# A hybrid decoder layer on eight cores: small vectors loaded first, the first weight block taken by token halves, and the final scaling in two parts

## What was changed

The small vectors (gains and gate tables) are loaded by the first issue of SyncE's queue instead of the second of ScalarE's. ScalarE splits the heads of both stripes before it scales x, and waits for the small vectors only between the two. For block 0 TensorE runs all three passes of both stripes on the first 448 tokens and then on the second 448; VectorE makes the low part of block 0 in two halves to match. ScalarE takes `value_rows(1)` ahead of a table load and the logarithm. The last scaling is done by VectorE in two parts of four blocks, the first stored by SyncE's queue and the second by ScalarE's; before, VectorE did two parts of three blocks and GpSimd one of two.

```diff
--- before.py
+++ after.py
@@ -242,8 +242,8 @@
         pt_done, pt_made, pt_odd, pv_done, spv_done, ao_made = (
             sem(n) for n in ("pt_done", "pt_made", "pt_odd", "pv_done", "spv_done", "ao_made"))
         ab_made, silu_made, s_made = sem("ab_made"), sem("silu_made"), sem("s_made")
-        x4_made, x4_sq, x4_sum, x4g_made, ss4_done, rb4_made, y_made, y_end_made = (
-            sem(n) for n in ("x4_made", "x4_sq", "x4_sum", "x4g_made", "ss4_done", "rb4_made", "y_made", "y_end_made"))
+        x4_made, x4_sq, x4_sum, x4g_made, ss4_done, rb4_made, y_made = (
+            sem(n) for n in ("x4_made", "x4_sq", "x4_sum", "x4g_made", "ss4_done", "rb4_made", "y_made"))
         block = ctx.enter_context(nc.Block())
 
         def high(m):
@@ -271,6 +271,7 @@
                     sp.dma_start(*unit(n, slice(MIDDLE if n < 2 else 0, KB))).then_inc(raw_in[n % NSLOT], 16)
                     loaded[0] += 1
 
+            sp.dma_start(small[:, :], t["small"]).then_inc(small_in, 16)
             sp.dma_start(xp[:, 0, 0:HC], t["x_before"][:, 0, 0:HC]).then_inc(first_in, 16)
             sp.dma_start(xp[:, 0, HC:PRE], t["x_before"][:, 0, HC:PRE]).then_inc(xp_in[0], 16)
             for k in range(1, KB):
@@ -321,7 +322,7 @@
             sp.wait_ge(mv_evac, 4)
             sp.dma_start(t["mem_v"], vnat[:, :, :]).then_inc(stored, 16)
             load_upto(UNITS - 1)
-            for n, (a, b) in enumerate(Y_PARTS[0:2]):
+            for n, (a, b) in enumerate(Y_PARTS[0:1]):
                 sp.wait_ge(y_made, n + 1)
                 sp.dma_start(t["y"][:, a:b, :], y_out_tile[:, a:b, :]).then_inc(stored, 16)
             sp.wait_ge(stored, (6 + len(Y_PARTS)) * 16)
@@ -399,12 +400,6 @@
                 pool.tensor_tensor(xg[:, d, :], xres[:, d, :], g_fin[:, d:d + 1].to_broadcast([P, NC]),
                                    ALU.mult).then_inc(x4g_made, 1)
 
-            a, b = Y_PARTS[2]
-            pool.wait_ge(rb4_made, 1)
-            pool.wait_ge(x4g_made, KB)
-            pool.tensor_tensor(y_out_tile[:, a:b, :], xg[:, a:b, :], rb4[:, :].unsqueeze(1).to_broadcast([P, b - a, NC]),
-                               ALU.mult).then_inc(y_end_made, 1)
-
         @block.scalar
         def _(act):
             made = [0]
@@ -434,11 +429,8 @@
 
             for n in range(2):
                 act.dma_start(raw[n][:, 0:HEAD, :], t["weights"][n].rearrange("p (k c) -> p k c", k=KB)[:, 0:HEAD, :]).then_inc(head_in[n], 16)
-                if n == 0:
-                    act.dma_start(small[:, :], t["small"]).then_inc(small_in, 16)
             act.preload_act_table_set(LN_EXP)
             act.wait_ge(setup, 4)
-            act.wait_ge(small_in, 16)
 
             def head_part(n):
                 act.wait_ge(head_in[n], 16)
@@ -447,11 +439,12 @@
             for k in range(KB):
                 if k == 0:
                     head_part(0)
+                    head_part(1)
+                    act.wait_ge(small_in, 16)
                     act.wait_ge(first_in, 16)
                     act.activation(xp_hi[:, 0, 0:HC], xp[:, 0, 0:HC], ACT.Copy, scale=g_mix[:, 0:1]).then_inc(xp_hi_made, 1)
                     act.wait_ge(xp_in[0], 16)
                     act.activation(xp_hi[:, 0, HC:PRE], xp[:, 0, HC:PRE], ACT.Copy, scale=g_mix[:, 0:1]).then_inc(xp_hi_made, 1)
-                    head_part(1)
                 else:
                     act.wait_ge(xp_in[k], 16)
                     act.activation(xp_hi[:, k, :], xp[:, k, :], ACT.Copy, scale=g_mix[:, k:k + 1]).then_inc(xp_hi_made, 1)
@@ -524,11 +517,11 @@
             act.wait_ge(q_evac, H)
             act.activation(qo[:, :, :], qo[:, :, :], ACT.Silu).then_inc(qo_made, 1)
 
+            value_rows(1)
             act.preload_act_table_set(LN_EXP)
             act.wait_ge(fo_made, H)
             act.wait_ge(kp_made, H)
             act.activation(lf[:, :, :], fo[:, :, 0:OWN], ACT.Ln).then_inc(lf_made, 1)
-            value_rows(1)
             act.wait_ge(b_made, 1)
             act.activation(eb[:, :, :], b_[:, :, :], ACT.Exp).then_inc(exps_made, 1)
             act.wait_ge(de_made, 2)
@@ -625,8 +618,8 @@
                 act.activation((ysum[:, :] if d == 0 else ysq[:, d % 2, :]), xres[:, d, :], ACT.Square).then_inc(x4_sq, 1)
             act.wait_ge(ss4_done, 1)
             rms(rb4[:, :], bank[DOWN_BANK[0]][:, 0:NC], rb4_made, D)
-            a, b = Y_PARTS[2]
-            act.wait_ge(y_end_made, 1)
+            a, b = Y_PARTS[1]
+            act.wait_ge(y_made, 2)
             act.dma_start(t["y"][:, a:b, :], y_out_tile[:, a:b, :]).then_inc(stored, 16)
 
         @block.vector
@@ -664,9 +657,10 @@
                         dve.wait_ge(head_hi, n + 1)
                         dve.tensor_tensor(w_hi[4 + n][:, 0:HEAD, :], raw[n][:, 0:HEAD, :], w_hi[n][:, 0:HEAD, :].bitcast(F32),
                                           ALU.subtract).then_inc(head_lo, 1)
-                dve.wait_ge(xp_hi_made, k + 2)
-                dve.scalar_tensor_tensor(xp_lo[:, k, :], xp[:, k, :], g_mix[:, k:k + 1], xp_hi[:, k, :].bitcast(F32), ALU.mult,
-                                         ALU.subtract).then_inc(xp_lo_made, 1)
+                for n, cols in enumerate((slice(0, HC), slice(HC, PRE)) if k == 0 else (slice(0, PRE),)):
+                    dve.wait_ge(xp_hi_made, n + 1 if k == 0 else k + 2)
+                    dve.scalar_tensor_tensor(xp_lo[:, k, cols], xp[:, k, cols], g_mix[:, k:k + 1], xp_hi[:, k, cols].bitcast(F32),
+                                             ALU.mult, ALU.subtract).then_inc(xp_lo_made, 1)
                 if k == 1:
                     for n in range(2):
                         dve.wait_ge(head_hi, n + 3)
@@ -953,7 +947,7 @@
                         dve.wait_ge(x4_sum, d - 1)
                     dve.tensor_tensor(ysum[:, :], ysum[:, :], ysq[:, d % 2, :], ALU.add).then_inc(x4_sum, 1)
             dve.wait_ge(rb4_made, 1)
-            for a, b in Y_PARTS[0:2]:
+            for a, b in Y_PARTS:
                 dve.wait_ge(x4g_made, b)
                 dve.tensor_tensor(y_out_tile[:, a:b, :], xg[:, a:b, :], rb4[:, :].unsqueeze(1).to_broadcast([P, b - a, NC]),
                                   ALU.mult).then_inc(y_made, 1)
@@ -981,11 +975,11 @@
 
             own = slice(HALO, HALO + NC)
 
-            def forget(h, k, passes=range(3)):
+            def forget(h, k, passes=range(3), halves=range(2)):
 
                 for m in passes:
                     w = (whi, wlo, whi)[m](F_UNIT[h], k)
-                    for n in range(2):
+                    for n in halves:
                         cols = slice(n * HC, (n + 1) * HC)
                         last = pe.matmul(bank[F_BANK[h] + n][:, 0:HC], w, (xp_hi, xp_hi, xp_lo)[m][:, k, cols],
                                          start=k == 0 and m == 0, stop=k == KB - 1 and m == 2)
@@ -1011,18 +1005,14 @@
                 if k == MIDDLE:
                     for h in range(2):
                         parts_ready(F_UNIT[h])
-                for m, x_ready in enumerate((xp_hi_made, None, xp_lo_made)):
-                    if x_ready:
-                        pe.wait_ge(x_ready, k + 1 if m or k == 0 else k + 2)
-                    for h in range(2):
-                        if k == 0 and m < 2:
-                            pe.wait_ge((head_hi, head_lo)[m], h + 1)
-                        if k == 0 and m == 0 and h == 0:
-                            pe.matmul(bank[0][:, 0:HC], whi(F_UNIT[0], 0), xp_hi[:, 0, 0:HC], start=True, stop=False)
-                            pe.wait_ge(xp_hi_made, 2)
-                            pe.matmul(bank[1][:, 0:HC], whi(F_UNIT[0], 0), xp_hi[:, 0, HC:PRE], start=True, stop=False)
-                        else:
-                            forget(h, k, (m,))
+                for n in ((0,), (1,)) if k == 0 else ((0, 1),):
+                    for m in range(3):
+                        if m != 1:
+                            pe.wait_ge((xp_hi_made, None, xp_lo_made)[m], n[0] + 1 if k == 0 else k + 2)
+                        for h in range(2):
+                            if k == 0 and n == (0,) and m < 2:
+                                pe.wait_ge((head_hi, head_lo)[m], h + 1)
+                            forget(h, k, (m,), n)
 
             pe.wait_ge(xog_made, 1)
             own_forget(0, used)
@@ -1316,7 +1306,7 @@
 F_BANK = (0, 2, 4, 0)
 Q_BANK = (2, 3, 7, 6)
 DOWN_BANK = tuple((FB - KB + d) % 8 for d in range(KB))
-Y_PARTS = ((0, 3), (3, 6), (6, 8))
+Y_PARTS = ((0, 4), (4, 8))
 DOWN_UNIT = tuple(FIRST["down"] + ((d + 1) * FB - 1) // KB for d in range(KB))
 
 OUTS = [("y", (P, KB, NC)), ("state_own", (P, H, P)), ("pool_own", (P, H, PAST)), ("mem_k", (P, KB, M)), ("mem_v", (P, 2, D)),
```

## The program it belongs to

```python
h = rmsnorm(x, g_mix[l])
proj = h @ w_in[l]
qr, fr, ir, gr, u = jnp.split(proj, ...)
logf = jnp.log(lb + (1.0 - lb) * jax.nn.sigmoid(fr))
...
x = x + jnp.concatenate([y_a, y_b], axis=-1) @ w_out[l]
x = x + cross_attend(rmsnorm(x, g_cross[l]), mem_k[l], mem_v[l], w_cq[l], w_co[l])
a, bgate = jnp.split(rmsnorm(x, g_ffn[l]) @ w_ffn_in[l], 2, axis=-1)
x = x + (jax.nn.silu(a) * bgate) @ w_ffn_out[l]
...
return rmsnorm(x, g_final), jnp.stack(new_h), jnp.stack(new_p)
```

## Baseline

| | |
|---|---|
| times of two runs | 372.11 and 432.12 us, median 402.12 us |
| profiled execution | 373.35 us |
| its span on the slowest core (core 6) | 371.6 us; the eight cores 368.0 to 371.6 us |
| TensorE matmul / weight load busy | 359.9 us (97%) / 341.5 us (92%) |
| VectorE, ScalarE, GpSimd busy | 141.3, 103.3, 35.2 us |
| HBM | 78.59 MB read, 3.21 MB written, 220 GB/s over the span |
| chain that ended last | TensorE 85%, VectorE 5%, DMA 2%, ScalarE 2% |

### Profiler output for the unedited kernel

One profiled execution on the slowest core, in us unless ns is written; L12 is line 12 of the kernel. 1 busy time (PEld: TensorE's weight loads), 2 busy tenths in 40 slices (PEclk: granted clock), 3 DMA queues, 4 the chain that ended last, 5 costly groups with the idle time before them and its releaser, 6 DMA issues.

```text
span 371.6 us, 6119 instructions; the slowest of 8 cores (368.0 to 371.6 us)
## 1 busy us (share of the span) xinstructions
PE 359.9 (97%) x2658; PEld 341.5 (92%) x2658; DVE 141.3 (38%) x227; ACT 103.3 (28%) x174; POOL 35.2 (9%) x55
## 2 busy tenths in 40 slices
PE   6899999999999999999999999999999999999992
PEld 5799999887889999999998889999999999999992
DVE  0761169985003479731455661141211212111111
ACT  3647675065102297010043341003101001020001
POOL 0010031061000008000300000120000000000001
PEclk9699999999999999999999999999999999999998
DMA  7999962700005998967999564999999999999701
GB/s 161 310 320 325 330 217 63 222 0 2 0 0 130 259 331 126 236 203 218 320 317 349 198 187 110 283 261 304 331 336 328 310 295 295 293 294 299 230 2 57
DMA packets 24534, 82.20 MB, mean 221 GB/s; under 512 B 4265, under 2 KB 5417, under 8 KB 23483
## 3 DMA queue, kind: packets, MB, share of 16 engines
q1 hardware_dynamic: 23931, 81.39, 73.0%
q10 hardware_dynamic: 576, 0.42, 0.4%
HBM read 78.59 MB, written 3.21 MB: 220 GB/s over the span
## 4 chain that ended last, share of the span: by engine, by line
PE 85%; DVE 5%; DMA 2%; issue 2%; POOL 2%; ACT 2%; DVEq 0%; ACTq 0%
PE pm L979 37%; PE pm L1306 11%; PE pm L990 8%; PE pm L1084 3%; PE pm L1085 2%; PE pm L1086 2%; DMA raw<-in_weights 2%; PE pm L1143 2%; PE pm L1144 2%; PE pm L1145 2%; PE pm L1223 2%; PE pm L1224 2%; PE pm L1225 2%; PE pm L1111 2%; DVE zt L690 2%
## 5 line engine op out<-in xcount | busy, mean ns | idle before, releaser
L979 PE MATMUL pm<-xg,raw 128*128 128x129 f32 x832 | 93.6, 275 | 0.0
L979 PEld LDWEIGHTS pm<-xg,raw 128*128 128x128 f32 x832 | 93.2, 191 | 0.0
L1306 PE MATMUL pm<-s,raw 128*128 128x129 f32 x352 | 39.5, 275 | 0.0
L1306 PEld LDWEIGHTS pm<-s,raw 128*128 128x128 f32 x352 | 39.4, 191 | 0.0
L420 ACT ACTIVATE w_hi<-raw 128x1024 fp32r<-128x1024 f32 (+1 forms) x24 | 23.6, 1014 | 48.2 <-DMA raw<-in_weights 32.3
L990 PE MATMUL pm<-xp_hi,w_hi 128*128 128x448 f32 x126 | 32.0, 389 | 1.5 <-ACT w_hi L445 1.5
L941 DVE TENSOR_TENSOR ab<-pm,rb 128x258 f32<-128x258 f32 x22 | 9.3, 427 | 62.1 <-PE pm L979 56.9
L644 DVE TENSOR_TENSOR w_lo<-raw,w_hi 128x1024 fp32r<-128x1024 f32 x20 | 25.2, 1278 | 8.6 <-ACT w_hi L420 8.4
L990 PEld LDWEIGHTS pm<-xp_hi,w_hi 128*128 128x128 f32 x126 | 25.0, 202 | 3.8 <-ACT w_hi L445 1.7
L618 ACT ACTIVATE ab<-ab 128x129 f32<-128x129 f32 x22 | 6.8, 311 | 63.5 <-DVE ab L941 63.5
L979 PE MATMUL pm<-xog,raw 128*128 128x129 f32 (+1 forms) x192 | 23.2, 279 | 0.0
(11 more groups left out here) (238 smaller groups left out, 520.4 us busy)
## 6 DMA issues: line engine op xcount, KB each, us to landing
raw<-in_weights SPq DMA_DIRECT2D x124, 512.0 KB, 7.9
xp<-in_x_before SPq DMA_DIRECT2D x7, 448.0 KB, 11.0
xt<-in_x_rows SPq DMA_DIRECT2D x3, 1024.0 KB, 21.1
xt<-in_x_rows SPq DMA_DIRECT2D x2, 512.0 KB, 21.5
mem<-in_mem SPq DMA_DIRECT2D x1, 1024.0 KB, 7.5
kc<-in_cache_k SPq DMA_DIRECT2D x1, 1024.0 KB, 8.7
vc<-in_cache_v SPq DMA_DIRECT2D x1, 1024.0 KB, 9.9
out_mem_k<-kT SPq DMA_DIRECT2D x1, 1024.0 KB, 12.0
```

The source lines that it names most:

```text
L979: last = pe.matmul(out, raw[u % NSLOT][:, k, :], x[:, k, cols], start=k == 0, stop=k == KB - 1)
L1306: last = pe.matmul(bank[DOWN_BANK[d]][:, 0:NC], raw[u % NSLOT][:, k, :], s[:, j, :], start=j == 0, stop=j == FB - 1)
```

## Timing with the edit

New time over old: 0.9891, so faster.

| | before | after |
|---|---|---|
| median of the runs | 373.56 us (10 runs) | 368.97 us (11 runs) |
| profiled execution | 373.35 us | 369.15 us |
| spans of the eight cores, mean | 370.34 us | 366.31 us |
| TensorE busy, slowest core | 359.9 us | 357.2 us |

The ratio after to before is 0.9891, 95% interval 0.9871 to 0.9912: faster by 1.1%, some 4.1 us (3.3 to 4.8). Three of the ten runs before and two of the eleven after took 6 to 16% longer than the others at a lower granted clock; they are in the medians and not in the ratio.

A forecast was written before the change was run, and what follows sets the result against it. TensorE, busy 97% of the span, was taken as the bound, so its start and interruptions count. 1.5 - 0.4 + 0.6 + 1.0 + 0.4 = 3.1 us off 372.11 to 373.35 us gave 369.7 us (367.0 to 372.6 in 8 of 10).

The forecast's parts named there:

- The first matmul 0.6 us earlier: At the start, small vectors land by about 7.5 us, so TensorE starts at about 7.8 us: 0.6 us gained.
- The second wait, 1.5 us for stripe 1's high part, goes: At the start, stripe 1's head lands by about 7.5 us, so TensorE's second wait disappears: 1.5 us gained.
- 0.4 us come back as a wait for block 1 of x: At the start, TensorE may wait for block 1 of x, which is issued later: some 0.4 us lost.
- A third of what the slow clock costs, 1.0 us, is saved: Until about 17 us, 6 us at half speed hold 3 us of full-speed work; a third, 1 us, is saved.
- The value rows ahead of the table load, 0.4 us: At the values, moving value rows 1 ahead of the table load removes TensorE's wait for vt: 0.4 us gained.
- The end, 0: At the last scaling, VectorE's two larger parts alone take about 1.4 us against 1.48 us before: counted as 0.
- The named way to slower: At the start, stripe 1's head still lands at 10.48 us, first matmul about 11.6 us, kernel about 374 us.

## Review

### Why the prediction was right, and where its terms were off

**The main cause.** The kernel became faster by 1.1% (0.9891, interval 0.9871 to 0.9912) mainly because the 28 KB of small vectors are loaded first. Of the 4.0 us by which the spans of the eight cores became shorter in the mean, 2.8 us were there when the products of stripes 0 and 1 were done. The vectors landed at 3.2 to 4.6 us instead of 7.0 to 9.3 us, and stripe 1's head with them by 7.5 us instead of 11.1 at the latest. With this one transfer moved and nothing else, the first product behind stripes 0 and 1 (that of the own tokens) started at a mean of 28.46 us, against 31.55 in the kernel before and 28.73 in the whole change, and the ratio was 0.9954 (0.9939 to 0.9969) on another chip. With this transfer alone put back the gain was gone (406.59 us against 405.75 for the kernel before, on a chip where the start's changes alone had 403.81).

**The sum.** The forecast was 369.7 us, a gain of 3.1; measured were 368.97 us and 4.1 (3.3 to 4.8). Its mechanisms were seen, but several terms were mis-sized, and that the start came out at 2.7 us forecast and 2.82 measured is luck: the errors cancelled.

- *The first matmul 0.6 us earlier.* It came 1.57 us earlier in the mean (8.98 to 7.41). The term was read from core 6, where it had stood at 8.46 us; the cores ranged from 8.06 to 10.37 us. One core was taken for eight. The wait for the first scaled half of x was 0.8 to 3.1 us (1.95 in the mean) and is 0 to 1.2 us (0.5) after the change.
- *The second wait, 1.5 us for stripe 1's high part, goes.* It went, but it had been there only on three cores of eight (0.9, 1.2 and 1.5 us), 0.45 us in the mean. The same error, the other way.
- *0.4 us come back as a wait for block 1 of x.* The waits for later blocks of x, block 1 above all, were 0.8 to 1.5 us, 1.09 in the mean: TensorE now starts before x is there, and its landing is the new limit of this stage.
- *A third of what the slow clock costs, 1.0 us, is saved.* The granted clock did not fall at all. In the kernel before it stood at half (1.2 GHz) for 3.4 us on six cores and 6.8 us on cores 3 and 6, worth 2.1 us of full-speed work in the mean; after the change it was 1.00 on all eight. On core 6, which the forecast read, the fall began at 9.8 us, during the second wait and not behind it. That the slow clock is a cost by itself was shown by putting matmuls on ones into TensorE's two waits: the data arrived no earlier in the mean, the clock stayed up on seven cores, and the ratio was 0.9973 (0.9950 to 0.9995), 1.1 us less. The Trainium skill, "TensorE: Matmul & The Clock Gate", What's actually happening, says that the throttled state is the default and activity releases it; by that, filling a gap pays though the work is thrown away, and the trace agrees.
- *The value rows ahead of the table load, 0.4 us.* The wait of 0.4 to 0.5 us for `vt` stood on all eight cores and is gone from all, and the stage became 0.66 us shorter (44.46 to 43.80 us in the mean; where the 0.2 us beyond the wait came from is not shown). This is argued from the two traces, as the new order was not run alone. It holds at full clock only: in a kernel with the old order, six cores at a clock of 0.86 to 0.91 had no such wait.
- *The end, 0.* With the new end alone the ratio was 1.0002 (0.9985 to 1.0019). The forecast's 1.4 us for VectorE's two larger parts, reckoned by the pace of the first old one (0.56 us for three blocks of eight), is 1.5 us by that pace; they took 1.30 us. The last store is issued 0.16 us earlier. The 0.7 us by which the cores' ends had moved between the two traces is largely the spread of the landings: from the inverse root to the end one core took 3.9 us and another 6.1.

**What of the change did nothing.** Without the token halves the own tokens' first product stood at 28.50 us, with them at 28.73; with neither them nor ScalarE's new order, only the small vectors moved, at 28.46. The halves shift the order of work within block 0, and behind it TensorE waits for later blocks of x in any case (on six cores of eight without the halves, on all eight with them).

**The named way to slower** was that ScalarE waits for stripe 1's head before it scales x. The mechanism is real: in the changed kernel ScalarE idles 0.7 to 2.9 us ahead of the second head, and the first matmul comes at 7.41 us where the kernel with only the small vectors moved has 6.49. It costs nothing that these traces show, since the wait for later blocks of x takes it up. With the small vectors put back behind the first head it does cost: first matmul at a mean of 10.32 us, own tokens' first product 0.7 us later than before the change, and 406.59 us against 405.75; the forecast had seen about 1 us in this. That the head would still land at 10.48 us was the part that did not come: it landed by 5.4 to 7.5 us.

**What stays open.** On the chips of the experiments, whose clock was lower for most of the span, the start alone brought 1.9 us (only the small vectors moved) and 2.3 us (all of the start's changes) in time, where the traces show 2.7 to 3.1 us at the own tokens' first product. The whole change was not run on those chips, so 1.1% stands for the chip that kept its clock. And why 28 KB took 5.7 to 8.0 us from issue to landing as the second issue of ScalarE's queue, but 2.4 to 3.7 us as the first of SyncE's, was not taken apart into place in the queue and neighbours. The Trainium skill, "DMA: Bandwidth & Descriptors", Specifications, puts the least transfer for full rate at 512 bytes; these have 224 per partition. No run here shows what that size costs by itself.

### What to carry to other kernels

Load what everything waits for first, however small it is: one 28 KB transfer behind a larger one held up ScalarE, VectorE and TensorE, and a moved line brought what the rewritten loops did not. When TensorE must wait in its first microseconds, look at the granted clock behind the wait: the half-speed stretch may cost as much as the wait, and filler matmuls that end before the data comes can buy part of it back (here 1.1 us, 0.2 to 2.0). And read a start's waits on every core before summing them, as single cores differ by 2 us.

### What the hardware showed that was not expected

- The clock fell after gaps that were short and not even empty. On core 6 TensorE was busy until 7.0 us, then idle for 1.5 us, ran two matmuls, was idle again for 1.5 us, and had half the clock from 9.8 us, inside the second gap, to 16.8 us, 5.9 us of which it worked without a break. The length of a gap does not settle it: on core 0 of the kernel before one wait of 1.9 us was followed by 3.4 us at half clock, while with filler matmuls ahead of it a wait of 2.0 us cost no clock (core 5), and in a kernel with the old start, two waits of 0.4 us cost none (core 0).
- A kernel's wait can vanish on a slower clock: the 0.4 us wait for `vt` is there at clock 1.00 and absent at 0.91 on the same chip in the same execution.
- VectorE beside GpSimd. In the old end its two equal operations (128x387, two SBUF inputs) took 0.56 and 1.00 us with GpSimd's running from the start of the first into the second; in the new end, alone, two of 128x516 took 0.69 us each. Three quarters of the work took 1.48 us, all of it 1.30 us. Nearly all of the loss is in the second operation: the first ran at almost the pace of the lone ones, though GpSimd worked beside it from 0.05 us behind its start. The Trainium skill, "GPSIMD Engine Reference", Specifications, says that GpSimd shares its SBUF interfaces with VectorE and contends with operations with two SBUF inputs. The trace agrees for the sum of the two (1.48 us against 1.30) and shows little of it in the first (0.56 us, where 0.52 is three quarters of 0.69).
